# Order of loads, masks and products in the chunked state scan of a two-block kernel

**Trace summary.** How to read it: one execution, slowest core, us unless ns; L and a number is a source line. 1 busy time by engine, 2 the same in 40 slices (tenths; PEclk the granted TensorE clock), 3 DMA queues, 4 the chain that set the end, 5 groups by cost and what they waited for, 6 DMA issues and landing times.

```text
span 3331.6 us, 39702 instructions
## 1 busy us (share of the span) xinstructions
PE 3189.6 (96%) x15786; PEld 2508.4 (75%) x15786; DVE 2047.3 (61%) x2783; ACT 1301.0 (39%) x1924; POOL 376.5 (11%) x412
## 2 busy tenths in 40 slices
PE   8998999999999999899999999998989899999998
PEld 7765677878787786578888877786667678888877
DVE  5545567664554646777777556686665777676334
ACT  2664435452525343742323224314434442323223
POOL 1010000110302010200000003140012300000012
PEclk9999999999999999899999999999999999999999
DMA  6210112222514132332224243422154432225232
GB/s 158 49 42 6 54 51 59 76 83 73 103 51 126 45 94 71 98 112 81 76 96 157 94 141 93 122 70 86 19 119 131 136 98 76 101 76 171 81 115 101
DMA packets 362981, 299.37 MB, mean 90 GB/s; under 512 B 54832, under 2 KB 324624, under 8 KB 362512
## 3 DMA queue, kind: packets, MB, share of 16 engines
q1 hardware_dynamic: 340400, 215.16, 22.6%
q0 software_dynamic: 22400, 81.69, 7.6%
HBM read 240.32 MB, written 52.95 MB: 88 GB/s over the span
## 4 chain that ended last, share of the span: by engine, by line
PE 78%; DVE 10%; ACT 5%; issue 4%; DMA 2%; SPq 0%; POOL 0%; ACTq 0%; DVEq 0%; POOLq 0%
PE PS L376 45%; PE PS L2483 13%; PE PA L2483 7%; PE PS L887 2%; DVE WL L340 1%; PE PA L898 1%; PE PB L1798 1%; DVE XL L2152 1%; DMA WS<-in_ffn_w_out_dram 1%; PE PB L910 1%; PE PA L416 1%; DVE ACC L2129 1%; PE PB L1146 1%; PE PB L1804 1%; PE PA L1780 1%
## 5 line engine op out<-in xcount | busy, mean ns | idle before, releaser
L376 PE MATMUL PS<-XH,WH 128*128 128x512 f32 x1744 | 592.9, 405 | 31.8 <-DVE XL L2152 19.0
L333 ACT ACTIVATE WH<-WS 128x1024 fp32r<-128x1024 f32 (+1 forms) x251 | 242.2, 968 | 846.6 <-PE PS L376 794.1
L376 PE MATMUL PS<-XH,WL 128*128 128x512 f32 x1680 | 554.4, 391 | 0.0
L376 PE MATMUL PS<-XL,WH 128*128 128x512 f32 x1648 | 543.0, 392 | 0.0
L376 PEld LDWEIGHTS PS<-XH,WH 128*128 128x128 f32 x1744 | 326.8, 189 | 127.3 <-DVE XL L2152 27.3
L340 DVE TENSOR_TENSOR WL<-WS,WH 128x1024 fp32r<-128x1024 f32 (+1 forms) x251 | 284.6, 1134 | 167.3 <-ACT WH L333 153.8
L376 PEld LDWEIGHTS PS<-XH,WL 128*128 128x128 f32 x1680 | 317.2, 189 | 67.7
L376 PEld LDWEIGHTS PS<-XL,WH 128*128 128x128 f32 x1648 | 311.3, 189 | 66.2 <-issue 2.2
L376 PE MATMUL PS<-TQH,WH 128*128 128x512 f32 x448 | 162.2, 397 | 7.9 <-DVE WL L340 7.9
L376 PE MATMUL PS<-TQH,WL 128*128 128x512 f32 x448 | 160.5, 393 | 0.0
L376 PE MATMUL PS<-TQL,WH 128*128 128x512 f32 x448 | 160.5, 393 | 0.0
(11 more groups left out here) (685 smaller groups left out, 6230.6 us busy)
## 6 DMA issues: line engine op xcount, KB each, us to landing
RAW<-in_ffn_w_in_dram SPq DMA_DIRECT2D x36, 1024.0 KB, 5.2
WS<-in_ffn_w_out_dram SPq DMA_DIRECT2D x48, 512.0 KB, 4.1
WS<-in_ssd_w_in_dram SPq DMA_DIRECT2D x40, 512.0 KB, 3.9
DEC<-ssd_decay_sums SPq DMA_DIRECT2D x32, 512.0 KB, 4.8
WS<-in_ffn_w_in_dram SPq DMA_DIRECT2D x32, 512.0 KB, 4.0
CDX<-ssd_decays SPq DMA_DIRECT2D x56, 256.0 KB, 3.7
TQF<-ffn_hidden POOLq DMA_DIRECT2D x14, 1024.0 KB, 8.2
x_residual<-ACC POOLq DMA_DIRECT2D x6, 2048.0 KB, 7.7
```

The lines of the kernel that those rows point to most:

```text
L333: nc.scalar.activation(WH[:, s, 0:cols], WS[:, s, 0:cols], ACT.Copy).then_inc(W_HI[s], 1)
L376: last = nc.tensor.matmul(PS[s][0:width, c], w[:, s, k * width:(k + 1) * width], x[:, k - x0, c], start=(k == 0 and j == 0), stop=(k == kt ...
```

**Old kernel.**

- median of three runs: 3336.86 us (3333.25 to 3344.32)
- the profiled execution: 3333.25 us, span 3331.6 us
- granted TensorE clock, mean: 0.986
- PE busy: 3189.6 us (96%)
- DVE / ACT / POOL busy: 2047.3 / 1301.0 / 376.5 us
- chain that ended last: PE 78%, DVE 10%, ACT 5%, issue 4%, DMA 2%

**Computes.**

```python
cs = jnp.cumsum(a_dt, axis=2)
seg = cs_h[..., :, None] - cs_h[..., None, :]
decay = jnp.where(causal, jnp.exp(jnp.where(causal, seg, 0.0)), 0.0)
cb = jnp.einsum('bclgn,bcsgn->bcgls', cc, bc)
y_diag = jnp.einsum('bcghls,bcsghp->bclghp', cb[:, :, :, None] * decay, xf)
states = jnp.einsum('bclgn,bclghp->bcghpn', bc, xf * decay_states[..., None])
# prev[c] = prev[c-1] * chunk_decay[c-1] + states[c-1]
y_off = jnp.einsum('bclgn,bcghpn->bclghp', cc, prev) * jnp.exp(cs)[..., None]
y = y_diag + y_off
```

**Change tried.** Three orders are changed. SyncE issues the load of the sums (DEC) of chunk c ahead of the loads of the decays (CDX) of chunk c - 1. GpSimd masks DEC of the next chunk ahead of making XDD of the next chunk. TensorE waits for the state and for both halves of CDX before any output product of the chunk, and goes pair of heads by pair: two diagonal products, then the two products with PREV; each product that opens a place has its start flag set.

```diff
@@ ssd_sync
             for c in range(2, TT):
+                ssd_load_sums(sp, g, c)
                 if c > 2:
                     ssd_load_decays(sp, g, c - 1)
-                ssd_load_sums(sp, g, c)
                 if c % 2 == 0:
                     ssd_load(sp, *after[c // 2 - 1])
             ssd_load_decays(sp, g, TT - 1)
@@ ssd_outputs
         pe.wait_ge(SMR, n + 1)
         if n:
             pe.wait_ge(SYT_OK, n)
-        y = lambda h: PB[SSD_P * (h % 2):SSD_P * (h % 2) + SSD_P, HALF + (h // 2) * P:HALF + (h // 2 + 1) * P]
-        for h in range(HPG):
-            last = nc.tensor.matmul(y(h), XTOK[:, c, h * SSD_P:(h + 1) * SSD_P], DEC[n % 2][:, h], start=(c == 0 or h < 2), stop=(c == 0))
         if c:
             pe.wait_ge(SPREV, 7 * g + c)
-            for a in range(2):
-                pe.wait_ge(SCTE, 2 * (7 * g + c) - 1 + a)
-                for h in range(4 * a, 4 * a + 4):
-                    last = nc.tensor.matmul(y(h), PREV[:, h * SSD_P:(h + 1) * SSD_P], CDX[a][:, h % 4], start=False, stop=(h >= HPG - 2))
+            pe.wait_ge(SCTE, 2 * (7 * g + c))
+        for f in range(4):
+            y = [PB[SSD_P * s:SSD_P * s + SSD_P, HALF + f * P:HALF + (f + 1) * P] for s in range(2)]
+            for s in range(2):
+                h = 2 * f + s
+                last = nc.tensor.matmul(y[s], XTOK[:, c, h * SSD_P:(h + 1) * SSD_P], DEC[n % 2][:, h], start=True, stop=(c == 0))
+            for s in range(2 if c else 0):
+                h = 2 * f + s
+                last = nc.tensor.matmul(y[s], PREV[:, h * SSD_P:(h + 1) * SSD_P], CDX[f // 2][:, h % 4], start=False, stop=True)
         last.then_inc(SYD, 1)
@@ ssd_pool
             for c in range(TT):
                 n = TT * g + c
+                if c < TT - 1:
+                    ssd_mask(pool, n + 1)
                 if c < TT - 2:
                     ssd_decayed_x(pool, g, c + 1)
-                if c < TT - 1:
-                    ssd_mask(pool, n + 1)
                 if 0 < c < TT - 1:
```

**Effect.** The kernel now needs 0.55% more time.

The changed kernel takes 3358.35 us (median of 8 runs), the kernel before 3340.39 us beside it: ratio 1.0055, 95% interval 1.0044 to 1.0066, so 18 us more (15 to 22). The time lies just above the predicted range (3331 to 3358), and the loss is over the 0.3% (10 us) within which the largest chance had been put. The kernel before is 3.5 us slower here than in the three runs from which the prediction started (3336.86), so the 18 us say more than the distance from 3342. The granted clock is 0.986 in both.

What follows compares the result with a forecast made beforehand. TensorE was taken as the limit, 8.67 us per chunk; +6 us of stalls on late CDX minus 0.8 us in the last group gave about +5, so 3342 us, 8 times in 10 between 3331 and 3358.

Steps and rivals of the forecast that it cites:

- An early mask is worth 0, and XDD still fits: GpSimd, mid-group: the mask is off the chain, so masking earlier gains 0; XDD (1.04 us) behind it still fits.
- "+6 us" of the later CDX: In 20 chunks where both loads meet, late CDX stalls TensorE about 0.6 us; half stalling fully gives about +6 us.
- worse case, at 3355 us: Late CDX delays the weight split on VectorE, whose load collides with the next pair: 3355 us; no separate chance given.
- TensorE sets the pace before: In the scan over chunks, TensorE alone fills the chain from chunk to chunk, a step of 8.67 us.
- The loads are served largely in the order of issue: If DEC and CDX loads queue in order, CDX is ready at about 875.4, while TensorE wants it at 874.84.
- The pairwise product order costs little: TensorE's output products: both kernels run the same 16 per chunk, so interleaving them is worth about 0.
- The gain foreseen for the last group (0.8 us): Only there the load of sums is on the chain; issuing it before the decay loads saves at most 0.80 us, once.

**Why the prediction was wrong.**

The prediction was 3342 us, a small loss of 5; the kernel measured 3358.35 us, 18 us more than the kernel before in the same runs (ratio 1.0055).

**The main cause.** Three reorderings meet at one spot. The load of CDX is issued behind that of DEC and lands later (median 4.8 us after issue, not 3.7). GpSimd, which now masks DEC first, makes XDD at the moment at which CDX is multiplied on VectorE, and the 56 products grow from 37.2 to 50.6 us in all. TensorE waits for both halves of CDX before any output product of the chunk. In two chunks of each group a load of weights, pushed back by the late products, comes on top. The sum shows as 16.1 us in 20 waits of TensorE for CDX, where there was none. Each of the three is needed for the full loss: with the load order put back the kernel was 4.3 us slower than before, with the mask order put back 4.7 us, with the waits put late about 4 us; the new load order alone made no measurable difference (ratio 0.9995, interval 0.9986 to 1.0005).

**"An early mask is worth 0, and XDD still fits" was the step that failed.** It asked only whether XDD would be ready in time for its reader. It was: TensorE never waits for it. What counts is which VectorE operation runs beside it. Before, XDD (869.17 to 870.21 us) stood beside the multiplication of DEC by C.B, which took its ordinary 1.22 us:

```profile
868.90 1.22 DVE L1932 TENSOR_TENSOR DEC<-DEC,PB 128x1024 f32<-128x1024 f32 x1 [3.54 <-ACT DEC L1911]
```

After the change it stands beside the CDX products, and a pair of them that took 1.33 us took 2.16. With the change complete but XDD held back until both products were done, they took 37.98 us in all, the stretch of the four groups fell from 669.4 to 660.5 us and the kernel from +18 to +8 us. This is the term left out of the sum: of 15.7 us lost in the stretch, 9.0 to 9.5 go with the overlap and 6.2 to 6.7 stay (XDD held back, or the mask order undone).

The Trainium skill, SBUF — State Buffer, section Who interferes with whom, says that a VectorE instruction with two inputs in SBUF contends with a GpSimd instruction that reads SBUF, and one with at most one input in SBUF (outside the 2-port modes) does not. The trace agrees on both sides: CDX times C reads two SBUF tiles and went from 1.33 to 2.16 us a pair; DEC times C.B has one input in PSUM and kept 1.22 us beside the same XDD.

**The "+6 us" of the later CDX had the right size by luck.** The prediction let half of the 20 chunks in which both loads meet stall by 0.6 us, because the second half of CDX would land 6.7 us after the first issue. Without the overlap (mask order undone) 6.2 us are lost, but elsewhere. TensorE's waits for CDX, by the chunk of the group, summed over the four groups (us):

| | third | fourth | fifth | sixth | seventh |
|---|---|---|---|---|---|
| whole change | 2.2 | 1.2 | 7.8 | 1.5 | 3.5 |
| mask order undone | 0.3 | 0 | 2.7 | 0 | 3.8 |
| XDD held back | 0.1 | 0 | 2.9 | 0 | 5.0 |

In the third, fourth and sixth chunk with the mask order undone the second half landed 5.2 to 5.8 us after the outputs before (6.2 in one of the twelve), and both products were done by 6.6 us (6.9 in that one), when TensorE came for them at 6.7. So the later load costs next to nothing there, even with the early wait. The fifth and seventh chunk have a load of weights issued 1.0 to 1.5 us ahead of the pair of loads (0.4 in the last group's seventh chunk), and in them the second half landed at 5.8 to 7.0 us. In the kernel before, that weight load was issued 1.9 to 2.7 us ahead (0.4 in the same one chunk). VectorE splits weights right after the CDX products of the chunk before, and the load waits for the split: in the changed kernel one split ends at 873.08 and the load is issued at 873.11. Later CDX products thus push the weight load into the next pair's. The chain of the kernel with the mask order undone, last group, fifth and seventh chunk, with the weight load (L324) in the chain of the seventh (start us, us, what):

```profile
1253.01 0.32 SPq L1655
1253.37 5.86 DMA CDX<-ssd_decays
1259.25 1.34 DVE CDX L2024 x2
1260.73 0.44 PE PB L1803 x4
...
1271.54 0.38 SPq L324
1271.97 0.79 SPq L1655
1272.80 4.47 DMA CDX<-ssd_decays
1277.30 1.31 DVE CDX L2024 x2
1278.74 0.44 PE PB L1803 x4
```

This is the collision that the prediction had told only as its worse case, at 3355 us. In the whole change 11.2 of the 16.1 us of waits stand in these eight chunks, up to 2.4 us each, and 4.9 us in the other twelve. What a wait costs is not won back, as the next CDX is loaded only at the end of the outputs that the wait delayed.

**What held.** TensorE sets the pace before (step 8.67 us). The loads are served largely in the order of issue: in the medians, DEC lands 0.9 us sooner after its issue and CDX 1.1 us later. The Trainium skill, DMA: Bandwidth & Descriptors, section Queues, rings and completion order, says that descriptors of one ring are consumed in order; the swapped landing times agree. The pairwise product order costs little: with it, the early wait and the mask order but the old load order, three of four groups took 189.0 to 189.2 us against 189.0, and the last 2.8 us more, where a wait for CDX of 1.8 us stood; the small loss there goes with the early wait. The gain foreseen for the last group (0.8 us) did not show in the changed kernel, whose last group took 88.33 us against 86.68; with the load order alone it took 86.28.

Left open: the pairwise order and the merged wait were not run alone. Nothing was run that removes the collision with the weight load by itself, so that it is behind the 6.2 to 6.7 us is read from where the waits stand in the traces, and not shown by an experiment.

**What to carry to other kernels.**

When an operation moves on an engine off the critical path, ask not only whether its reader still gets it in time but what it will run beside: GpSimd next to a VectorE operation with two SBUF inputs cost 0.8 us a time here, as much as the whole of a stall. A buffer that is reloaded only after its last use closes a loop (use, issue, landing, product, use). Write down its length against the period of the bottleneck before taking the slack away with a merged wait: here, with the products that need CDX last, both halves could be ready as late as 8.0 us after the outputs before without a wait of TensorE, and with all products behind the wait only 6.7 us. Look at each kind of chunk by itself: the average stall of 0.8 us was made of twelve chunks with 0.2 to 0.7 us and of eight with a weight load close ahead and 0.6 to 2.4 us. Changes that cost little by themselves can spend the same slack, so that undoing any one of them gives most of the time back.

**What the runs showed of the hardware.**

The two 128x512 products of VectorE (both inputs in SBUF) took 1.33 us alone and 2.16 us with a 1.04 us product of GpSimd started 0.03 us ahead of them. Even the subtraction of the weight split (128x1024, both inputs in SBUF, 1.22 us alone) was hit in the changed kernel, where the end of GpSimd's mask and the start of its XDD fell into it, and XDD was too, 2.01 us instead of 1.04. Which of the two GpSimd operations held up the split is not shown:

```profile
850.72 1.09 POOL L2029 TENSOR_SCALAR_AFFINE_SELECT DEC<-DEC 128x1024 f32<-128x1024 f32 x1 [8.26 <-DMA DEC<-ssd_decay_sums]
...
851.17 1.72 DVE L340 TENSOR_TENSOR WL<-WS,WH 128x1024 fp32r<-128x1024 f32 x1
...
851.78 2.01 POOL L2035 TENSOR_TENSOR XDD<-XTOK,EDX 128x512 f32<-128x512 f32 x1
```

A weight load (512 KB) issued 1.0 to 1.5 us ahead of the loads of DEC (512 KB) and CDX (two of 256 KB) let the second half of CDX land 5.8 to 7.0 us after the outputs before; with none so near it was 5.2 to 5.8 us in eleven of twelve chunks (kernel with the mask order undone).

The other unexpected thing: 53 us of VectorE waiting for late loads, spread over 23 waits, cost nothing that the medians show while the products that read them came last.
